# Expert units of 128 rows fed by casting gathers and VectorE copies, the barriers around them removed, and a four-buffer last stage

**Profiler page.** One profiled execution on the slowest core, in us unless ns is written; L12 is line 12 of the kernel. 1 busy time (PEld: TensorE's weight loads), 2 busy tenths in 40 slices (PEclk: granted clock), 3 DMA queues, 4 the chain that ended last, 5 costly groups with the idle time before them and its releaser, 6 DMA issues.

```text
span 3000.7 us, 39293 instructions; the slowest of 8 cores (2964.8 to 3000.7 us)
## 1 busy us (share of the span) xinstructions
PE 2138.0 (71%) x14208; PEld 1274.9 (42%) x14208; DVE 1385.5 (46%) x1976; ACT 913.4 (30%) x868; POOL 744.9 (25%) x699
## 2 busy tenths in 40 slices
PE   0258999999999915677777776767877787776221
PEld 0023444444444414455555554544545455554000
DVE  0145444333378863444444444444444454444455
ACT  1133110000023313434434343434444344443111
POOL 0000000000001134334344433333434344331000
PEclk9669999999999957899898989989888889998565
DMA  9995777788856537696887969787696937673754
GB/s 178 190 221 100 123 127 136 134 138 140 163 171 168 173 110 261 227 337 248 306 298 248 349 217 323 245 300 258 231 375 239 352 116 260 227 232 131 292 229 177
DMA packets 112283, 656.62 MB, mean 219 GB/s; under 512 B 46792, under 2 KB 49352, under 8 KB 65376
## 3 DMA queue, kind: packets, MB, share of 16 engines
q0 software_dynamic: 87888, 537.46, 61.8%
q1 hardware_dynamic: 24208, 116.64, 11.9%
HBM read 924.61 MB, written 92.39 MB: 339 GB/s over the span
## 4 chain that ended last, share of the span: by engine, by line
DMA 43%; PE 36%; DVE 9%; issue 5%; ACT 2%; SPq 2%; POOL 1%; POOLq 1%; DVEq 0%; another core or an unknown queue 0%; ACTq 0%
DMA stage<-w_down,widx 35%; PE ps L873 24%; PE ps L1182 6%; PE ps L1198 3%; DMA wa<-w_ada 2%; DMA out<-ft 2%; DMA stage<-w_down 1%; DVE ft L1280 1%; ACT ring L1087 1%; POOL stage L1044 1%; DVE ft L1282 1%; DMA rbb<-rb 1%; PE ps L833 1%; DVE ysb L1158 1%; PE psT L1167 1%
## 5 line engine op out<-in xcount | busy, mean ns | idle before, releaser
L1087 ACT ACTIVATE ring<-stage 128x2048 bf16<-128x2048 f32 x282 | 536.3, 1908 | 655.0 <-DMA stage<-w_gate_up,widx 418.8
L1182 PE MATMUL ps<-hgT,ring 128*128 128x256 bf16 x6016 | 670.6, 273 | 18.1 <-ACT sg L1110 13.9
L1182 PEld LDWEIGHTS ps<-hgT,ring 128*128 128x128 bf16 x6016 | 589.1, 98 | 103.1 <-issue 24.7
L1117 DVE CAST ring<-stage 128x2048 bf16<-128x2048 f32 x282 | 347.4, 1232 | 398.2 <-DMA stage<-w_gate_up,widx 202.0
L1198 PE MATMUL ps<-ring,actT 128*128 128x512 bf16 x1504 | 426.2, 436 | 133.1 <-DVE ysb L1158 130.2
L1167 PE MATMUL psT<-identb,hgr 128*128 128x128 bf16 x1504 | 125.0, 249 | 334.0 <-DVE hgT L1123 242.8
L873 PE MATMUL ps<-h,wc 128*128 128x512 bf16 x1536 | 336.5, 379 | 0.0
L1158 DVE SCALAR_TENSOR_TENSOR ysb<-ps,tk,gate 128x512 bf16<-128x512 f32 x376 | 274.7, 748 | 101.4 <-PE ps L1198 95.4
L1198 PEld LDWEIGHTS ps<-ring,actT 128*128 128x128 bf16 x1504 | 153.8, 110 | 385.2 <-issue 298.8
L1052 POOL DMA_INDIRECT y_scr<-ysb,tk x94 | 106.2, 1130 | 638.0 <-DVE ysb L1158 635.3
L1167 PEld LDWEIGHTS psT<-identb,hgr 128*128 128x128 bf16 x1504 | 111.4, 113 | 342.0 <-issue 341.0
(11 more groups left out here) (161 smaller groups left out, 1649.0 us busy)
## 6 DMA issues: line engine op xcount, KB each, us to landing
wa<-w_ada POOLq DMA_DIRECT2D x64, 1024.0 KB, 10.4
xb<-x SPq DMA_DIRECT2D x16, 1024.0 KB, 7.0
x_scr<-xb SPq DMA_DIRECT2D x16, 1024.0 KB, 9.0
yy<-y_scr SPq DMA_DIRECT2D x16, 1024.0 KB, 7.5
x1t<-x_scr SPq DMA_DIRECT2D x16, 1024.0 KB, 5.4
out<-ft POOLq DMA_DIRECT2D x16, 1024.0 KB, 4.4
wc<-w_c POOLq DMA_DIRECT2D x8, 1536.0 KB, 11.4
yf<-x SPq DMA_DIRECT2D x10, 1024.0 KB, 39.8
```

The lines of the kernel that those rows point to most:

```text
L1087: act.activation(out=ring[g % NRING][:, :hp], in_=stage[g % NPC][:, :hp], func=AF.Copy).then_inc(cast_a, 1)
L1117: dve.tensor_copy(out=ring[g % NRING][:, hp:], in_=stage[g % NPC][:, hp:]).then_inc(cast_d, 1)
L1182: m = pe.matmul(bank[f % 2][:, :UT], lhsT=w[:, k, half * 128:(half + 1) * 128], rhs=hgT[u % 2][:, k, :], start=(k == 0), stop=(k == KD - 1))
```

**Timings so far.**

| | us |
|---|---|
| median of the 3 runs shown | 3005.25 (2989.75 to 3092.74) |
| profiled execution, device time | 3002.29 |
| its span (core 3, the slowest) | 3000.7 |
| spans of the 8 cores | 2964.8 to 3000.7 |
| PE busy | 2138.0 (71%) |
| DVE busy | 1385.5 (46%) |
| ACT busy | 913.4 (30%) |
| POOL busy | 744.9 (25%) |

**Task.**

```python
h = modulate(rms_norm(x, norm2_g), shift2, scale2)
grp = argmax(h @ w_router_group + b)                 # 1 of 4 groups
top_val, top_idx = top_k(expert logits of grp, 2)    # 2 of its 8 experts
gates = p_grp * softmax(top_val)
# for each expert e, over the rows sent to it:
g, u = split(rows @ w_gate_up[e])                    # 2048 -> 512 + 512
y = (silu(g) * u) @ w_down[e] * gate                 # 512 -> 2048
x = x + gate2 * sum of the token's two y
out = modulate(rms_norm(x, norm_f_g), shift_f, scale_f)
```

**Patch.**

- **Units.** 66 units of 128 rows instead of 47 of 256. The first six are fixed: units 2e and 2e+1 are the first 256 rows of expert e, for e = 0, 1, 2; their weights are loaded by plain (casting) transfers into `kept[e]`, those of experts 0 and 1 during the output projection, those of expert 2 after it. The other 60 slots are dealt out on the chip: expert e starts no earlier than slot 2(e-3), so most experts get two slots, the second of them a repeat or empty.
- **Weights.** A piece is gathered as float32 and lands as bfloat16 in one staging set (`kept[0]`); DVE copies it (bfloat16 to bfloat16, 4096 elements per partition) into one of two sets, `kept[1]` and `kept[2]`, in turn, for every unit, also a repeated one. ACT has no cast left. A gather into the staging piece i waits for that piece's copy for the unit before (`copied[i]`).
- **Matmuls.** The tokens are the stationary operand and the weights the moving one, 512 columns. The product is then transposed (four 128x128) and ACT copies it. PE's order of a round: gate/up of unit r, tokens of r+1, down of r-1, transpose of r.
- **No barriers**; the gathers' buffers, `gate2` and the table lie where free space is, `sp_moe` loads the fixed units' records as soon as the list is scattered, and the last stage's x1 tiles and vectors are loaded as soon as the staging pieces are free.
- **Last stage.** Four buffers of each kind.
- **Start.** `dve_norm(0)` no longer waits for the constants; x tiles 4 to 7 wait for 13 pieces instead of 10, and 8 on for 15; the list's emptying moves behind the x loads, the router's weights and a triangle behind the first v tiles. `w_v` goes out after piece 14 and no longer waits for the emptied list; piece 17 and `w_u` wait for the first v tiles. In the v chunk two tiles are turned after each of a quarter's first two tiles, and `dve_modulate` follows the second.

```diff
-UT = 256
-NU = NE + (2 * S - NE) // UT
+UT = 128
+NSE = 3
+NSU = 2 * NSE
+NDU = NE - NSE + (2 * S - (NE - NSE)) // UT
+NU = NSU + NDU
...
-            dve.wait_ge(sp_const, 10 * 16)
-            dve.tensor_copy(out=basec[:], in_=ecst[:]).then_inc(chain, chained.up())
             dve_norm(0)
...
-        phase(1)
...
             def pool_weights(u, i):
...
-                if u > 0:
-                    pool.wait_ge(cast_a, NPC * (u - 1) + i + 1)
-                    pool.wait_ge(cast_d, NPC * (u - 1) + i + 1)
-                pool.indirect_dma_start(out=stage[i][:, :], out_offset=None, in_=rows,
+                if u > NSU:
+                    pool.wait_ge(copied[i], u - NSU)
+                elif i < 4:
+                    pool.wait_ge(gu_done, 2)
+                else:
+                    pool.wait_ge(dn_done, 8)
+                pool.indirect_dma_start(out=kept[0][i][:, :], out_offset=None, in_=rows,
...
+            def pool_moe():
+                for u in range(NHG):
+                    pool.wait_ge(hg_clear, u + 1)
+                    pool_tokens(u)
+                for i in (1, 2, 3):
+                    pool_kept(2, i)
+                pool.wait_ge(units_ready, 1)
...
+                for r in range(NU):
+                    if NSU <= r + 1 < NU:
+                        for i in (0, 1):
+                            pool_weights(r + 1, i)
+                    if r >= 2:
+                        pool_out(r - 2)
+                    if NSU <= r + 9 < NU:
+                        pool_table(r + 9)
+                    if r + NHG < NU:
+                        pool_tokens(r + NHG)
+                    if r >= NSU:
+                        for i in (4, 5):
+                            pool_weights(r, i)
+                    if NSU <= r + 1 < NU:
+                        for i in (2, 3):
+                            pool_weights(r + 1, i)
...
+            def dve_copy(u, i):
+                dve.wait_ge(w_in_place[i], 16 * (u - NSU + 1))
+                ring_free(dve, u, i)
+                dve.tensor_copy(out=home_of(u, i)[:], in_=kept[0][i][:]).then_inc(copied[i], 1)
...
             def dve_moe():
+                for r in range(NU + 1):
+                    if NSU <= r < NU:
+                        for i in (2, 3):
+                            dve_copy(r, i)
+                    if r < NU:
+                        dve.wait_ge(silu_done, r + 1)
+                        if r >= 1:
+                            dve.wait_ge(at_done, r)
+                        dve.tensor_tensor(out=av[:], in0=sg[:], in1=ps[1][:], op=ALU.mult).then_inc(act_done, 1)
+                    if r >= 1:
+                        dve_result(r - 1, 0)
+                    if NSU <= r + 1 < NU:
+                        for i in (0, 1):
+                            dve_copy(r + 1, i)
+                    if r >= 1:
+                        for og in (1, 2, 3):
+                            dve_result(r - 1, og)
+                    if NSU <= r < NU:
+                        for i in (4, 5):
+                            dve_copy(r, i)
...
             def pe_gate_up(u):
+                    for half in range(2):
+                        for k in range(4):
+                            m = pe.matmul(ps[half][:], lhsT=hgT[u % 2][:, 4 * i + k, :], rhs=w[:, k, half * DE:(half + 1) * DE],
+                                          start=(i == 0 and k == 0), stop=(i == 3 and k == 3))
...
             def pe_moe():
+                pe_tokens(0)
+                for r in range(NU + 1):
+                    if r < NU:
+                        pe_gate_up(r)
+                    if r + 1 < NU:
+                        pe_tokens(r + 1)
+                    if r >= 1:
+                        pe_down(r - 1)
+                    if r < NU:
+                        pe_act(r)
...
-            phase(2)
...
             def dve_sum(ti):
-                j = ti % 2
-                dve.wait_ge(x1_full[j], 16 * (ti // 2 + 1))
-                if ti >= 2:
-                    dve.wait_ge(out_done[j], 16 * (ti // 2))
+                j = ti % NF
+                dve.wait_ge(x1_full[j], 16 * (ti // NF + 1))
+                if ti >= NF:
+                    dve.wait_ge(out_done[j], 16 * (ti // NF))
```

More of the change, by code:

```diff
@@ L435, in pool_mix, with act_squares @@
             pool.wait_ge(pool_const, 32)
-            pool.wait_ge(scattered, 2 * NT * 16)
-        def act_squares(q):
-            for ti in range(TPQ * q, TPQ * q + TPQ):
+            pool_kept(2, 0)
+        def act_squares(q, first, last):
+            for ti in range(TPQ * q + first, TPQ * q + last):
                 home, a = x_home(ti)
@@ L655, in dve_in @@
                     dve_early(2 * half, ti)
[L656 to L657 removed]
+                    if half == 0 and ti + TPQ < NT:
                         if ti % TPQ == 0:
@@ new lines, in build @@
+            moe = Region(AT_TMP + 8192, AT_KEEP).take
+            hgT = [moe(f"hgT{j}", [128, KD, 128], BF16) for j in range(2)]
+            last_y = moe("ysb3", [128, D], BF16)
+            sg = moe("sg", [128, DE])
+            late = Region(AT_DEAD, TOP - BASE).take
+            av = late("av", [128, DE], BF16)
+            aT = late("aT", [128, KE, 128], BF16)
+            ysb = [at(f"ysb{j}", [128, D], BF16, AT_H1 + (36864, 57344, 61440)[j]) for j in range(NY - 1)] + [last_y]
+            tkf = tk[:].rearrange("p n f -> p (n f)").bitcast(F32).rearrange("p (n f) -> p n f", f=4)
@@ new lines, in pool_moe, with sp_moe @@
+                for u in (NU - 2, NU - 1):
+                    pool_out(u)
+            def sp_moe():
+                for u in range(NSU):
+                    row = u // 2 * S + u % 2 * 128
+                    sp.dma_start(out=tk[:, u, :], in_=list_d[row:row + 128, :])._wait_ge(tk_clear, 1).then_inc(tk_first, 16)
+                for i in range(2):
+                    sp.wait_ge(copied[i], NU - NSU)
+                    sp.dma_start(out=modv[:, i, :], in_=modr_d[6 + i].partition_broadcast(128)).then_inc(mod_in, 16)
+                for ti in range(NF):
+                    sp.wait_ge(copied[2 + ti], NU - NSU)
+                    sp_x1(ti)
+                for j in range(NY):
+                    sp.wait_ge(y_out[j], 16 * len(range(j, NU, NY)))
@@ new lines, in pe_weights_in, with pe_tokens @@
+            def pe_weights_in(u, i):
+                if u >= NSU:
+                    pe.wait_ge(copied[i], u - NSU + 1)
+                elif u % 2 == 0 and i in (0, 4):
+                    if i == 0:
+                        pe.wait_ge(kept_g[u // 2], 64)
+                    else:
+                        pe.wait_ge(kept_d[u // 2], 32)
+            def pe_tokens(u):
+                pe.wait_ge(hg_full[u % NHG], 16 * (u // NHG + 1))
+                for hf in range(2):
+                    if u >= 1:
+                        pe.wait_ge(hgT_done, 2 * u - 1 + hf)
+                    for k in range(8 * hf, 8 * hf + 8):
+                        m = pe.transpose(out=psT[:, k * 128:(k + 1) * 128], in_=hg[u % NHG][:, k * 128:(k + 1) * 128], identity=identb[:])
+                    m.then_inc(htr_done, 1)
```

566 lines of the change are left out of this document (262 added, 304 removed).

**Estimate beforehand.** The expert stage alternated between DMA-bound loads and PE-bound units. The path to 2408 us plus a 150 us last stage gave 2558; start -28, v chunk -20 and projection +5 made 2515 us, range 2410 to 2680.

**After the run.** The kernel now needs 11.4% less time.

Four runs of the changed kernel have a median of 2667.65 us (lowest 2661.81) beside 3018.68 us for four of the kernel before on the same chip: ratio **0.886, 95% interval 0.875 to 0.897**. The forecast was 2515, range 2410 to 2680. The time lies inside the range and 153 us above the forecast, and most of this text is about where they come from. One of the four executions of the changed kernel, 2738.68 us, fell into a slower state of the chip, in which the cores of one die are granted a lower clock; the ratio leaves such executions out. The profiled execution took 2661.81 us; its slowest core is now core 5 with a span of 2660.2 us (the cores: 2597.3 to 2660.2). Before, it was core 3, and core 5 had 2994.6.

What follows compares the result with a forecast made beforehand.

Steps and rivals of the forecast that it cites:

- The forecast's own case: Whole kernel: 38.5 to 44 us per loaded expert, giving 2440 to 2605 us; chance 0.58.
- 42 + 12 + 150: After the last weights land: 42 us of PE work, 12 to the first y load, 150 for the last stage.
- 39.4 us, and 1.6 for loops at low clock: 41: Expert loading: weights at 346 GB/s plus token rows take 39.4 us per expert; some low-clock loops add 1.6.
- 29 experts x 41 = 1189: Dynamic expert loading: 29 experts at 41 us each, from 1165 to the last pieces landing at 2354 us.
- units at 12.5 us: Expert stage's start: fixed units 0 to 5 take 12.5 us each, first dynamic gather about 1165 us.
- List scattered 1098; ... about 1108: Hand-over to the experts: after records, token gather and transposes, unit 0's gate/up starts about 1108; the 50 us to 1157.6 go.
- Start, -28 predicted: Start: `xn` comes at about 45 us, pieces flow, first v matmul at about 148 against 176.5; range -10 to -40.
- v chunk, -20 predicted: v chunk: 24.5 us of scaling waits fall, two tiles turned at once may cost some; range 0 to -27 us.
- Up to the end of the projection, +5 predicted: Output projection: expert weights raise DMA's share from 0.57 to about 0.92, PE might wait; range 0 to +25 us.
- +60: Last stage: 60 us more if the store were waited for after all.
- Rival 1: Expert loading: loop outlasts its cover, leaving a gap per expert, 47 us each, 2690 us; POOL lock 2730; chance 0.17.
- Rival 5: Start and output projection give nothing back because of contention: forecast + 60, 2575 us; chance 0.08.

Runs made afterwards that it cites:

- run 5: Changed kernel with each weight gather reading half the bytes without a cast and DVE casting them (weights not the reference's): 2413.29 us profiled, 2447.55 us second execution.
- group 7: Two runs of the changed kernel dealing slots differently: experts starting at slot 3(e-3), 2782.87 us, or as soon as the expert before is done, 2888.23 us.
- Run 1: Changed kernel with three weight pieces of experts 1 and 2 issued behind the first token gathers instead of around the last scatters: 2646.05 us, ratio 0.884.
- Run 3: Changed kernel with PE turning the first four tiles after weight piece 7 instead of one each after pieces 3 to 6: 2670.28 us, ratio 0.891.
- Run 4: Changed kernel with the v chunk turning one tile at a time again, scaling after the fourth: one execution, 2708.84 us beside 3090.82 for the kernel before.
- run 2: Changed kernel with expert 0's six pieces loaded singly behind projection tiles 1 to 11 instead of in pairs: 2655.18 us, ratio 0.887.
- run 6: Changed kernel with DVE copying only a quarter of each weight piece, the rest of the tile left old: 2642.05 us.
- three_slots: Changed kernel with expert e starting at slot 3(e-3) instead of 2(e-3), so more experts get three slots: 2782.87 us.
- packed: Changed kernel with each expert starting as soon as the one before is done, leaving empty slots to the last expert: 2888.23 us.
- half_read: Same as run 5: changed kernel with weight gathers reading half the bytes, uncast: 2413.29 us profiled, 2447.55 us second execution.

**Why the prediction was right in kind and 145 us of span short.**

The forecast's own case held: the loading slots run with DMA full and the loop between them is covered; in a two-slot expert the low clock makes no gap and the copies cost 0.6 us. What it got wrong, on core 5's clock (predicted, measured, error):

| step | predicted | measured | error |
|---|---|---|---|
| first v matmul | 148 | 165.3 | +17 |
| first v to first u matmul (107 - 20) | 87 | 101.0 | +14 |
| from there to the end of the output projection | 780 | 801 | +21 |
| projection's end to first gate/up | 50 | 81 | +31 |
| first gate/up to first dynamic gather | 57 | 54 | -3 |
| dynamic loading, 29 experts | 1189 | 1257 | +68 |
| last landing to the end (42 + 12 + 150) | 204 | 201 | -3 |

The errors sum to 145 with rounding, 2660.2 less 2515.

- **The period was right partly by luck.** "39.4 us, and 1.6 for loops at low clock: 41" met 41.2 (40.6 and 41.8). But the 1.6 us stood for a gap, and there is none: the share is 1.01 at 176 GB/s. Instead the rate is 5% under the one assumed: 12.58 MB and about 1 MB of token rows in 41.2 us are 330 GB/s read, not 346. The two errors cancel. That a cast takes about the time of the bytes it reads, as the prediction had it, fits run 5. PE's clock did fall to 0.81, and it costs nothing under DMA.
- **The step that failed most: "29 experts x 41 = 1189".** It gave every expert the two-slot period, though the routing's counts were at hand (up to 429 rows). A staging piece comes free only when it has been copied for its expert's last slot; a third slot adds some 20 us on this core in which the next load can't start. Three of them are 60 of the 68 us. The runs of group 7 show both halves: more three-slot experts cost 15 to 17 us each there, and a slot without a load takes 16.2 us. That such a slot's length lies in the copies (11.6 without, 16.2 with, 11.4 to 12.8 with short ones) was hidden in the sum: "units at 12.5 us" holds for the six that copy nothing. In a three-slot expert short copies save only 0 to 3 us, so there they are not the whole of it; what else fills the third slot was not followed up.
- **Hand-over, +31.** "List scattered 1098; ... about 1108" priced the scatter's landing at nothing to speak of and named the 73 us of kept loads in the same sum without asking what they would do to it. Run 1: 21.6 of the 31 us are that landing.
- **Start, -28 predicted, -11 came.** "`xn` comes when x lands (about 45 us)": the x tiles landed at 36.9, 62.3 and 69.8, since constants, pieces and x share the DMA engines. The sum of bytes was made at 346 GB/s, and the stretch moved 186 GB/s landed at a share of 0.94. Run 3: filling DMA's hole at 70 to 80 us gains nothing.
- **v chunk, -20 predicted, -5 to -9 came.** The waits for the scaling did fall, from 24.5 us on core 3 to one of 5.9 on core 5, ahead of the first v matmul; waits for `wa`, `xn` and ACT's `h` took their place. "Two tiles turned at once may cost some" was the right doubt, with too small a price. Run 4: turning two at a time gives 2 to 7 us of it on five cores and nothing on core 5.
- **Up to the end of the projection, +5 predicted.** It was 15 us longer on core 5, 10 more than predicted and within the range given; run 2 shows that where the pieces go out matters for 4 to 10 of it. DMA's share from 850 to 1058 us became 0.76, not 0.92. Of the table's other 11 us, 6 are the difference between core 3, on whose clock the sum was made, and core 5 (242.6 and 248.8 us for the projection before); about 5 lie in the chunks between and were not followed up.
- **Last stage, right.** 139 us measured against 150; two buffers cost 75 us where "+60" stood. (The "146/0.345" of the sum is a slip for 46 MB; its result, 134 us, is right.)
- **Rivals.** Rival 1's gap in every expert didn't come; what came instead is a gap in each expert with a third slot, by another mechanism, with a share of 0.75 to 0.77 there. POOL's issues did grow by 0.2 us (run 6); at most 0.6 us per expert can be theirs, where 7.4 stood. Rival 5 (start and projection give nothing back) came true in good part: 52 of its 60 us by the table's first three lines. The copy's price by the Trainium skill ("VectorE: DVE Perf Modes", the tier table), estimated at 1.23 us, agrees with the trace's 1232 ns. The trap that the Trainium skill describes in "SBUF — State Buffer" agrees with the longer issues of run 6; a loss of time that is surely its own no run here shows.

**What to carry to other kernels.**

When a loop is bound by loads, count its period per iteration that really occurs: an iteration that holds a staging buffer one round longer stops the loads for that round, and one expert in ten can cost as much as a wrong rate. Before bulk loads are moved ahead of a hand-over, look at which small transfer the other engines wait for there: behind weight loads a scatter took 27 us instead of 5. Work that is nearly free under DMA (six copies per slot) sets the pace where DMA has nothing to do.

**What the runs showed of the hardware that was not expected.**

- A scatter of 128 records on POOL's queue landed 26.7 us after its issue with weight loads issued ahead of it, 5.2 us without them.
- A casting gather fills the DMA engines with half the landed bytes: 176 GB/s landed (330 read) at a share of 1.01; read without a cast at half the bytes, 224 GB/s landed at 0.66.
- The last slot's empty gather (row numbers out of bounds, nothing to move) still held PE up: in the chain of the changed kernel 8.5 us from 2494.45, while the last stage's x1 tiles were being loaded. That it waits its turn behind them is my reading; no run tested it.
- The memory counter rose from 924.6 to 1098.5 MB, though both kernels fetch each expert's weights once. The runs explain it. All eight cores of a run show the same value, whatever their routing, and so do `three_slots` and `packed`; `half_read`, whose 360 weight gathers ask for 1.05 MB each instead of 2.10, shows the line below. It is 377.5 MB less, which is 360 x 1.05. So an issued gather counts in full, also where its row numbers are out of bounds and nothing moves. The kernel before issues 282 such gathers: 78 more are 163.6 MB, 12 more fixed pieces 25.2 and 28 fewer token gathers of 0.52 MB -14.7, in all 174.1 where the counter rose by 173.9. The written side agrees: 28 fewer scatters of 0.52 MB are 14.7, and it fell from 92.4 to 77.7. So the counter does not tell the bytes moved here.

```profile
HBM read 721.00 MB, written 77.71 MB: 331 GB/s over the span
```
